# Half of the compression weights laid into the activation rows and sent after the first token half

**Trace summary.** The page is one execution under the profiler, slowest core; times in us unless marked ns, Lnnn a source line. Parts: engine busy times, 40 slices in busy tenths (PEclk is TensorE's granted clock), DMA queues, the critical chain, the costliest instruction groups (busy, mean ns, idle before and its releaser), DMA issues.

```text
span 590.9 us, 7901 instructions; the slowest of 8 cores (585.7 to 590.9 us)
## 1 busy us (share of the span) xinstructions
PE 570.6 (97%) x3147; PEld 413.4 (70%) x3147; DVE 289.1 (49%) x487; ACT 184.4 (31%) x280; POOL 201.8 (34%) x104
## 2 busy tenths in 40 slices
PE   7899999999999999999999999999999999999983
PEld 3677887887887887887887887898598454333320
DVE  2653599875565566566245492257531622211002
ACT  3443842423323323324222221138421443211010
POOL 0333446544454454453645454346351000000000
PEclk8999999999999999999999999999999999899997
DMA  8992766766466466466566992748999989999991
GB/s 223 344 337 85 226 205 229 231 213 215 149 207 214 148 209 214 158 195 205 186 203 213 298 280 88 232 117 240 326 315 329 343 245 311 336 339 312 338 328 39
DMA packets 49769, 139.18 MB, mean 236 GB/s; under 512 B 5314, under 2 KB 10306, under 8 KB 48450
## 3 DMA queue, kind: packets, MB, share of 16 engines
q1 hardware_dynamic: 49588, 138.60, 72.0%
q10 hardware_dynamic: 144, 0.08, 0.1%
HBM read 138.39 MB, written 0.26 MB: 235 GB/s over the span
## 4 chain that ended last, share of the span: by engine, by line
PE 87%; DMA 7%; ACT 2%; DVE 2%; SPq 1%; issue 1%; POOL 0%; DVEq 0%
PE psum L677 21%; PE psum L679 21%; PE psum L678 21%; PE psum L787 12%; DMA ada_first<-in_ada 4%; DMA ring<-in_ffn_out 3%; PE psum L827 1%; PE psum L951 1%; PE psum L716 1%; PE psum L1122 1%; PE psum L820 1%; PE psum L695 1%; PE psum L844 1%; PE psum L843 1%; PE psum L845 1%; PE psum L1002 1%
## 5 line engine op out<-in xcount | busy, mean ns | idle before, releaser
L643 POOL TENSOR_TENSOR w_lo<-raw,w_hi 128x1024 fp32r<-128x1024 f32 x74 | 185.1, 2503 | 231.3 <-ACT w_hi L1186 231.2
L677 PE MATMUL psum<-h_hi,w_hi 128*128 128x512 f32 x352 | 138.6, 394 | 0.0
L678 PE MATMUL psum<-h_lo,w_hi 128*128 128x512 f32 x352 | 137.1, 390 | 0.0
L679 PE MATMUL psum<-h_hi,w_lo 128*128 128x512 f32 x352 | 137.1, 389 | 0.0
L1659 DVE SCALAR_TENSOR_TENSOR acc<-ada_raw,cact,acc 128x512 f32<-128x512 f32 x98 | 107.5, 1133 | 38.7 <-DMA ada_raw<-in_ada_w 38.6
L1186 ACT ACTIVATE w_hi<-raw 128x1024 fp32r<-128x1024 f32 x74 | 78.1, 1056 | 92.2 <-PE psum L679 68.0
L677 PEld LDWEIGHTS psum<-h_hi,w_hi 128*128 128x128 f32 x352 | 66.1, 188 | 17.5 <-issue 3.7
L679 PEld LDWEIGHTS psum<-h_hi,w_lo 128*128 128x128 f32 x352 | 66.1, 188 | 14.1
L678 PEld LDWEIGHTS psum<-h_lo,w_hi 128*128 128x128 f32 x352 | 66.1, 188 | 13.2
L677 PE MATMUL psum<-act_hi,w_hi 128*128 128x512 f32 (+1 forms) x198 | 73.0, 368 | 0.0
L679 PE MATMUL psum<-act_hi,w_lo 128*128 128x512 f32 (+1 forms) x198 | 72.4, 366 | 0.0
(11 more groups left out here) (304 smaller groups left out, 707.1 us busy)
## 6 DMA issues: line engine op xcount, KB each, us to landing
ada_raw<-in_ada_w SPq DMA_DIRECT2D x112, 256.0 KB, 4.6
raw<-in_ffn_in SPq DMA_DIRECT2D x44, 512.0 KB, 4.2
ring<-in_ffn_in SPq DMA_DIRECT2D x32, 512.0 KB, 10.3
ring<-in_mix_w SPq DMA_DIRECT2D x24, 512.0 KB, 7.8
ring<-in_ffn_out SPq DMA_DIRECT2D x22, 512.0 KB, 15.7
ada_first<-in_ada SPq DMA_DIRECT2D x8, 1024.0 KB, 14.7
raw<-in_ffn_out SPq DMA_DIRECT2D x16, 448.0 KB, 3.9
ring<-in_ffn_in SPq DMA_DIRECT2D x16, 384.0 KB, 15.0
```

Source lines behind the costliest of these rows:

```text
L643: gp.tensor_tensor(w_lo[:, p % 4, :], raw[:, p % 2, :], w_hi[:, p % 4, :].bitcast(F32), ALU.subtract).then_inc(split_done, 1)
L677: pe.matmul(o_, w_hi[:, wslot, ws], xh, start=first, stop=False)
L678: pe.matmul(o_, w_hi[:, wslot, ws], xl, start=False, stop=False)
L679: return pe.matmul(o_, w_lo[:, wslot, ws], xh, start=False, stop=last)
```

**Starting point.**

| | before |
|---|---|
| time, median of 3 runs | 591.57 us (591.11 to 592.37) |
| the profiled execution: its own time | 592.69 us |
| its span, slowest core (core 1) | 590.9 us |
| PE, ACT, DVE, POOL busy, share of span | 97%, 31%, 49%, 34% |
| mean granted TensorE clock of core 1 | 0.985 |
| share of DMA in the chain that ended last | 7% |
| `w1k`, `w1v` (2,048 KB each): issued | 400.8, 402.3 us |
| `w1k`, `w1v`: from issue to landing | 12.0, 17.4 us |
| first matmul that reads them (L951) | 449.6 us |

**Computes.**

```python
x = layer_norm(ALPHA * x + 0.5 * mod(0, 2) * swiglu(h, ffn1_w_in[l], ffn1_w_out[l]), ln1_g[l], ln1_b[l])
...
def compress(k, pos, w1, w2):
    b_, g_, s_, d_ = k.shape
    kc = k.reshape(b_, g_, s_ // CMP_STRIDE, CMP_STRIDE, d_)
    blocks = jnp.concatenate([kc[:, :, :-1], kc[:, :, 1:]], axis=3) + pos
    blocks = blocks.reshape(b_, g_, -1, CMP_BLOCK * d_)
    return jax.nn.gelu(blocks @ w1) @ w2
...
kc = compress(k_cmp, cmp_pos_k, cmp_k_w1, cmp_k_w2)
vc = compress(v_cmp, cmp_pos_v, cmp_v_w1, cmp_v_w2)
```

**Change tried.** One buffer `w1s` takes the place of `w1k` and `w1v`, with 1,024 bytes of value weights and 1,024 bytes of key weights in each row of 2,048 bytes, on the places of the activation rows. The key weights, in the upper halves, are sent as soon as the first token half of the last tile is done (`half_made`), ahead of the raw weights of group i = 2; the value weights are sent where both were sent before. The matmuls read the new places.

```diff
-        w1k = at("w1k", [P, PAIRS, 256], B)
-        w1v = at("w1v", [P, PAIRS, 256], B + 16384)
+        w1s = at("w1s", [P, PAIRS, 2, HALF], B)
+        assert tokens_of(0).start == HALF and (B - O_REGION) % 2048 == 0
...
             for i in range(GROUP):
+                if i == 2:
+
+                    sp.wait_ge(half_made, 1)
+                    sp.dma_start(w1s[:, :, 1, :], w1[0, :, :, :]).then_inc(w1_landed, 16)
                 need(sp, split_done, B_KV + i - 1)
                 for k in range(2 * i, 2 * i + 2):
                     to = GROUP * (k % 2) * P
...
             sp.wait_ge(panels_used, B_KV)
-            for kv, buffer in enumerate((w1k, w1v)):
-                sp.dma_start(buffer[:, :, :], w1[kv, :, :, :]).then_inc(w1_landed, 16)
+            sp.dma_start(w1s[:, :, 0, :], w1[1, :, :, :]).then_inc(w1_landed, 16)
+            for kv in range(2):
                 p = N_PANELS - 2 + kv
                 panel(p, kv_w[p - B_KV, :, :])
...
-                                    (w1k, w1v)[kv][:, i, :], start=(i == 0), stop=(i == PAIRS - 1))
+                                    w1s[:, i, 1 - kv, :], start=(i == 0), stop=(i == PAIRS - 1))
```

**Effect.** Run time went up by 1.2%.

The kernel became slower: 598.48 us (597.76 to 598.85) against 591.34 us (589.79 to 592.37) for the kernel before, 7.1 us; the ratio is 1.0116, 95% interval 1.0096 to 1.0136. A second measurement of the same pair gave 1.0098 (1.0067 to 1.0128).

The account below looks back on a forecast made before the run. TensorE was taken to set the pace, waiting for the weight stream only near the end. The stall's 2.7 us was added to 591.57 us, with no gain from the stream's lead: 594.3 us, range 591.0 to 596.8 us.

Parts of the forecast that it names:

- The direction and the path: Before the first h tiles: raw i = 2 loads behind 2,048 KB stall in-order ScalarE, delaying key matmuls; slower, chance 0.75.
- the size of ScalarE's stall: Ahead of the h tiles, ScalarE wants raw weights at 398.37 us; stall 2.6 to 4.4 us, everything behind about 2.7 us later.
- the transfer: On the DMA queue: 2.1 MB take 7.6 us, 0.5 MB behind 1.9 us at 277 GB/s; 6.2 and 1.5 at 340.
- 1.4 us to the first bytes: On the queue: semaphore near 391.9 us, raw weights landing near 401 to 402.8 us, counted from about 393.3 us.
- the slack of 0.8 us: Beside ScalarE's stall: slack takes up to 0.8 us of it before key matmuls move.
- The lead of the stream: Ring stream: some 6 us removed ahead of it, lost in the slot-held hole from 459.46 us; if half survives, 588.6 us.
- The wait at the end: Near the kernel's end: TensorE's wait for the weight stream stays; the strongest opposite case shortens it by 3 us.

**Why the prediction was wrong.**

The main cause of the measured outcome: the 2,048 KB of compression weights stood in the one DMA queue ahead of two raw loads of key/value weights (512 KB together) that ScalarE needs about 5 us later, just before it makes the first h tiles, the inputs of the key products. ScalarE stood still for 6.15 to 9.70 us on the eight cores, where it had stood 1.43 us before, TensorE then waited 4.4 to 7.9 us for the first h tile, and the key products and all that follows moved later. With the raw loads issued first and everything else as changed, the kernel took 0.9997 (0.9983 to 1.0011) of the time of before, against 1.0116 (1.0096 to 1.0136) for the change; each ratio compares two kernels on one chip.

- *The direction and the path.* Forecast: slower, by the raw loads behind the large transfer, ScalarE's order and the h tiles. This held. Halving the early bytes left waits of 2.18 to 4.42 us and a ratio of 1.0029; keeping the queue's wait for the half pass but putting the raw loads first gave 0.9998; the new layout alone, with both transfers at the old place, gave 0.999.
- *The failed step: the size of ScalarE's stall.* The prediction said that it "stalls 2.6 to 4.4 us" and moved everything by 2.7 us. Less the 1.43 us waited for TensorE before, the new wait is 4.7 to 8.3 us, 7.3 us on core 1, and the time moved by 7.1 us. The term that was too small is the transfer. It was put at 1.4 us to the first bytes and 7.6 + 1.9 us at 277 GB/s, 10.9 us at most, or less at 340 GB/s. On core 1 it took 13.7 us from the issue at 393.82 us to ScalarE's start at 407.49 us: at least 2.2 us without a byte, then 2.6 MB by 406 us at a mean of 261 GB/s, (209 + 232 + 312 + 334 + 220) / 5 over five windows, and 1.5 us more until ScalarE ran. So of the 2.8 us above 10.9, 0.8 lie before the first byte, 0.5 in the rate, and 1.5 behind the last byte, for which the sum had no term. A mean of 340 GB/s was not held on this core, which sets the time. The 1.4 us to the first bytes and the slack of 0.8 us came from no row that the prediction shows.
- *One core taken for eight.* The stall was sized from the rate of one core, and the middle of a range was taken less a slack. The time is that of the slowest core, and the wait is unequal: 6.15 to 6.80 us on cores 0, 2, 4 and 6, 8.77 to 9.70 us on cores 1, 3, 5 and 7. The slack of "up to 0.8 us" was about 0.3 us on core 1, where the first h tile came 9.1 us later and the projection of the own tokens 8.8 us later (1.8 us of both were there ahead of the transfers).
- *The lead of the stream is lost.* Forecast: the 2.1 MB taken from ahead of the ring gain nothing, as the stream is held by ring slots near 480 us. That it gains nothing held: with the raw loads put first, and so with the early bytes but without the stall, two chips gave 0.9997 and 0.9998. Where the lead goes is read from the trace and not isolated by a run: in the changed kernel the DMA share was 0.51 at 480 to 485 us, and another part of the lead went at 416 to 420 us, where the share was 0.23 and 0.17 and the ring's first load left 8.6 us later than before.
- *The wait at the end "stays".* Not quite, in the profiled executions. Core 1 was 8.8 us late at 424 us, 8.5 us when the last long wait for the ring began, 6.5 us when it ended (TensorE's idle time for the ring there fell from 4.1 to 2.6 us), and 5.0 us at the end of its span. The prediction left out that such a wait gives time back. How much the median of the executions gets back isn't shown.
- *The half clock.* The granted clock has two levels here, 1.2 and 2.4 GHz. In the changed kernel it fell at 406 to 408 us (0.64), when TensorE had stood idle since about 403 us, and was 0.50, the lower one, at 408 to 412 us. It cost nothing that can be seen: from the first h tile to the projection of the own tokens core 1 took 15.4 us, and 15.7 us in before at the full clock. At the end it did cost. In before, TensorE of core 1 was busy for only 0.57 of the 2 us at 576 to 578 us, waiting for the ring; the granted clock was 0.50 at 580 to 582 us, and the last matmuls took 0.84 us each. In the changed kernel TensorE was busy for 1.44 of the 2 us at 582 to 584 us, the clock stayed at 1.00, and the same matmuls took 0.42 us. From the end of the wait to the last of them passed 4.3 us in before and 2.8 us in the changed kernel, which is the step from 6.5 to 5.0. Windows and chain of before, core 1, then of the changed kernel, core 1:

```profile
580.00:582.00 2.00, 2.00 (x8) 0.48 (x4) 0.00 (x0) 0.00 (x0) 0.00 (x0) 0.50 0.00 0
580.36 0.84 PE psum L787
...
586.00:588.00 2.00, 1.88 (x10) 0.43 (x6) 0.00 (x0) 0.00 (x0) 0.00 (x0) 1.00 0.00 0
586.17 0.42 PE psum L791
```

That ScalarE's order turns a late weight into late h tiles was tried by making three h tiles ahead of the split of the late weights, with the transfers as in the change: ratio 1.0051 (1.0036 to 1.0066), about half of the loss. Of the rest some 0.9 us is the price of the new order itself, seen on the cores where no load was late.

The Trainium skill, "DMA: Bandwidth & Descriptors", section "Queues, rings and completion order", says that each DMA engine takes the descriptors of one ring in their order. The traces agree: the 512 KB issued right behind the 2,048 KB were first used 13 us later, and those issued ahead of them were never waited for.

**What to carry to other kernels.**

An early transfer is free only if nothing that is wanted soon stands behind it in its queue: look for the next small load on that queue, when its reader wants it, and put the large transfer behind it. Size such a wait by issue-to-landing times measured with all cores busy and by the worst core, not by the bytes over a rate: the time before the first byte and behind the last made up 3.7 of the 13.7 us here. And before moving bytes out of a stream's way, look whether the stream later stands at its slots; if it does, expect the lead to be lost there.

**What the runs showed of the hardware.**

The two cores of a pair didn't get the same rate for the same transfer. Windows of the changed kernel, first run, cores 4 and 5; the last two columns are DMA share and GB/s. Times count from each core's own start, so windows stand beside each other only roughly.

```profile
core 4: us, PE busy (x) PEld busy (x) DVE busy (x) ACT busy (x) POOL busy (x), PEclk, DMA share, GB/s
...
394.00:396.00 2.00, 2.00 (x19) 2.00 (x18) 0.71 (x5) 0.86 (x1) 1.06 (x1) 1.00 1.09 374
396.00:398.00 2.00, 2.00 (x19) 2.00 (x18) 1.79 (x5) 0.00 (x0) 1.33 (x1) 1.00 1.10 347
398.00:400.00 2.00, 0.70 (x6) 0.50 (x5) 0.32 (x1) 0.00 (x0) 0.00 (x0) 1.00 1.14 284
...
core 5: us, PE busy (x) PEld busy (x) DVE busy (x) ACT busy (x) POOL busy (x), PEclk, DMA share, GB/s
...
394.00:396.00 2.00, 2.00 (x20) 2.00 (x19) 1.17 (x4) 0.00 (x0) 0.00 (x0) 1.00 0.40 84
396.00:398.00 2.00, 2.00 (x20) 2.00 (x19) 0.85 (x6) 1.13 (x2) 0.54 (x1) 1.00 1.15 281
398.00:400.00 2.00, 2.00 (x20) 2.00 (x19) 1.42 (x4) 0.00 (x0) 1.85 (x1) 1.00 0.83 230
```

Core 4, which issued at 390.0 us, moved 347 to 374 GB/s and waited 6.49 us; core 5, at 392.5 us, moved 230 to 281 GB/s and waited 8.83 us. In the second measurement of the changed kernel the parts were changed: cores 0, 2, 4 and 6 waited 8.45 to 9.16 us and the others 6.32 to 6.76 us. In both runs the core that issued later, by its own clock, waited longer, in every pair (0 and 1, 2 and 3, and so on), and so it was with half of the bytes ahead: 3.31, 4.42, 2.92 and 4.04 us on the later cores, 2.43, 2.62, 2.18 and 2.33 us on the earlier ones. That the pair shares a limit is argued from this and was not isolated by a run.

The Trainium skill, "HBM Reference", section "Specifications (TRN2)", has it that two cores share one memory domain of about 716 GB/s, and that each gets about 358 GB/s when both stream. The uneven waits are what sharing could give, but no run here shows the limit itself: at 396 to 398 us the two cores moved 347 and 281 GB/s, 628 in all, and a window later 284 and 230. The even halves aren't what these windows show.
